# Cross attention with two buffers a head and softmax on pairs of tiles, and sums of squares taken tile by tile

### Which function is being tuned?

```
def rmsnorm(x, g):
    x32 = x.astype(jnp.float32)
    y = x32 * lax.rsqrt(jnp.mean(x32 * x32, axis=-1, keepdims=True) + RMS_EPS)
    return (y * g.astype(jnp.float32)).astype(x.dtype)
...
def memory_cross_attention(h, mem_n, wq, wkv, wo):
    B, S, _ = h.shape
    M = mem_n.shape[1]
    q = (h @ wq).reshape(B, S, XA_HEADS, XA_HD)
    kv = (mem_n @ wkv).reshape(B, M, 2, XA_HEADS, XA_HD)
    s = jnp.einsum('bshd,bmhd->bhsm', q, kv[:, :, 0]).astype(jnp.float32) * (XA_HD ** -0.5)
    p = jax.nn.softmax(s, axis=-1).astype(h.dtype)
    o = jnp.einsum('bhsm,bmhd->bshd', p, kv[:, :, 1]).reshape(B, S, XA_W)
    return o @ wo
...
        x = x + merged @ w_out[layer]
        x = x + memory_cross_attention(rmsnorm(x, xa_norm_g[layer]), rmsnorm(mem, mem_norm_g[layer]),
                                       xa_wq[layer], xa_wkv[layer], xa_wo[layer])
        h = rmsnorm(x, ffn_norm_g[layer])
        if layer % 2 == 0:
            x = x + swiglu(h, dense_w_gate_up[layer // 2], dense_w_down[layer // 2])
        else:
            x = x + moe_ffn(h, moe_router[layer // 2], moe_w_gate_up[layer // 2], moe_w_down[layer // 2])
    return rmsnorm(x, final_norm_g)
```

### What was edited?

- The heads of cross attention run one into the other: query, key, softmax and transposed tiles exist twice, the key unit comes ahead of the query unit (in the stream of weights too), and TensorE works on the query and key units of head h+2 around the transposes and the values of head h. Hand-written loops are unrolled.
- Score tiles go in pairs: one maximum, one reciprocal and one scaling for two tiles, and one copy for four transposes. The four maxima and sums of a head have columns of their own.
- The squares of X (and of the memory) are made tile by tile as the additions to X finish, and a matmul of ones for tile k is put behind the work of tile k+1. The table set is loaded ahead of it.
- The last norm's output is stored in four parts.

The diff, cut to its core:

```diff
@@ -291,12 +291,11 @@
         gu, low, hid = ([t[:, i * CAP:(i + 1) * CAP] for i in range(2)] for t in (tB, tD, tC))
         at[0] = 0
         xv = arena(2, XH * P)
-        xvh = arena(2, P)
-        xq = arena(SEQ)
-        xk = arena(MEM)
-        xp = arena(2, MEM)
-        xpT = arena(2, SEQ)
-        xst = arena(2, 4)
+        xq = [arena(SEQ) for _ in range(2)]
+        xk = [arena(MEM) for _ in range(2)]
+        xp = [arena(TT, MEM) for _ in range(2)]
+        xpT = [arena(2, SEQ) for _ in range(2)]
+        xmax, xsum = ([arena(TT) for _ in range(2)] for _ in range(2))
         gmem = tE[:, 0:KT]
...
@@ -353,6 +355,9 @@
 
         GB = (6, 7, 0, 1, 6, 7, 0, 1)
 
+        def squares(k, n=SEQ):
+            return (tA, tB if n == SEQ else tE)[k % 2][:, 0:n]
+
         def gate_slot(it, n, b):
             return (DN_AT + it * (DN_UNITS + FILL_UNITS) + DN_UNITS + 2 * n + b + (n >= 2)) % RING
 
@@ -416,9 +421,10 @@
             e = part(turns * 2 + 1)
             for v in (1, 2, 3, 0, *range(RING, FT)):
                 load(v % RING, ebase + e * PART_UNITS + 2 * FT + v)
-            sp.wait_ge(dve_sp, 1).then_inc(dve_sp, -1)
-            sp.dma_start(out_t, final).then_inc(store_out, 16)
-            sp.wait_ge(store_out, 16)
+            for k in range(0, KT, 2):
+                sp.wait_ge(dve_sp, 1).then_inc(dve_sp, -1)
+                sp.dma_start(out_t[:, k:k + 2, :], final[:, k:k + 2, :]).then_inc(store_out, 16)
+            sp.wait_ge(store_out, 16 * KT // 2)
 
 
...
+            def scatter(x, sums=False):
 
                 for f in range(KT):
                     b = 2 + f % 4
+                    if sums and f > 2:
+                        sum_tile(f - 3, 6)
                     if f % 4 == 0:
...
+            def sum_tile(k, b, n=SEQ):
+
+                pe.wait_ge(sq_full, 1).then_inc(sq_full, -1)
+                mm(ps[:, b, 0:n], C[:, C_ONE:C_ONE + P], squares(k, n),
+                   start=(k == 0), stop=(k == KT - 1)).then_inc(sq_free, 1)
...
+                    if n:
+                        sum_tile(n - 1, 4, MEM)
+                sum_tile(KT - 1, 4, MEM)
                 for b in range(2, 4):
                     take(b)
-                sumsq(MEM, 3)
                 pe.wait_ge(dve_pe, 1).then_inc(dve_pe, -1)
-                with pe.Fori(0, KT // RING):
-                    for s in range(RING):
-                        unit(s, s % 2, M_hi, M_lo).then_inc(to_dve, 1)
-
-                sumsq()
+                for u in range(KT):
+                    unit(u % RING, u % 2, M_hi, M_lo).then_inc(to_dve, 1)
+                    if u:
+                        sum_tile(u - 1, 2)
+
                 for u in range(4):
+                    if u == 1:
+                        sum_tile(KT - 1, 2)
                     pe.wait_ge(split_full[u], 1).then_inc(split_full[u], -1)
                     for t in range(2):
...
+                for b in range(2, 8):
+                    pe.sem_inc(acc_free[b], 1)
+
+                def keys(h):
+
+                    unit(2 * h % RING, 1, N_hi, N_lo, MEM).then_inc(to_dve, 1)
+
+                def queries(h):
+
+                    unit((2 * h + 1) % RING, 0, h_hi, h_lo, fresh=(h == 0)).then_inc(to_dve, 1)
+
+                def scores(h):
+
+                    pe.wait_ge(dve_pe, 2).then_inc(dve_pe, -2)
+                    for t in range(TT):
+                        if t % 2 == 0:
+                            take(2 + t // 2)
+                        last = mm(ps[:, 2 + t // 2, (t % 2) * MEM:(t % 2 + 1) * MEM], xq[h % 2][:, t * P:(t + 1) * P],
+                                  xk[h % 2], start=True, stop=True)
+                        if t % 2 == 1:
+                            last.then_inc(to_dve, 1)
+
+                def turn(h):
+
+                    for b in range(2):
+                        pe.wait_ge(dve_pe, 1).then_inc(dve_pe, -1)
+                        take(4 + b)
+                        for i in range(2):
+                            for k in range(2):
+                                last = nc.tensor.transpose(ps[:, 4 + b, k * MEM + i * P:k * MEM + (i + 1) * P],
+                                                           xp[h % 2][:, 2 * b + i, k * P:(k + 1) * P], ident)
+                        last.then_inc(to_act, 1)
+
+                def values(h):
+
+                    pe.wait_ge(act_pe, 2).then_inc(act_pe, -2)
+                    take(6 + h % 2)
+                    for k in range(2):
+                        last = mm(ps[:, 6 + h % 2, :], xv[:, k, h * P:(h + 1) * P], xpT[h % 2][:, k, :],
+                                  start=(k == 0), stop=(k == 1))
+                    last.then_inc(to_dve, 1)
+
+                keys(0)
+                queries(0)
                 pe.wait_ge(act_pe, 1).then_inc(act_pe, -1)
-                unit(0, 0, h_hi, h_lo, fresh=True).then_inc(to_dve, 1)
-                unit(1, 1, N_hi, N_lo, MEM).then_inc(to_dve, 1)
-
...
-                    head(True, (2 * h + 2) % RING)
-                head(False)
+                scores(0)
+                keys(1)
+                queries(1)
+                scores(1)
+                for h in range(XH - 2):
+                    keys(h + 2)
+                    turn(h)
+                    queries(h + 2)
+                    values(h)
+                    scores(h + 2)
+                for h in range(XH - 2, XH):
+                    turn(h)
+                for h in range(XH - 2, XH):
+                    values(h)
...
@@ -922,9 +970,13 @@
                             c = (j * 4 + k) * P
                             last = prod3(ps[:, (b, 2 + b)[j], :], w_hi[:, u, c:c + P], w_lo[:, u, c:c + P],
                                          B_hi[:, k, :], B_lo[:, k, :], k == 0, k == 3)
-                    last.then_inc(to_dve, 1)
-
-                sumsq()
+                        last.then_inc(to_dve, 1)
+                    if u:
+                        for j in range(2):
+                            sum_tile(2 * u - 2 + j, 4)
+                for j in range(2):
+                    sum_tile(KT - 2 + j, 4)
+
                 if lay % 2 == 0:
                     for part in range(DENSE_PARTS):
...
@@ -946,7 +998,9 @@
                                 if c == KT - 1 and k < FT - 1:
                                     last.then_inc(split_free[s], 1)
                             last.then_inc(to_dve, 1)
-                    sumsq()
+                            if part == DENSE_PARTS - 1 and d:
+                                sum_tile(d - 1, 2)
+                    sum_tile(KT - 1, 2)
                     continue
                 for k in range(KT):
                     pe.wait_ge(dve_pe, 1).then_inc(dve_pe, -1)
...
-                scatter(PT[1])
-                sumsq()
+                take(6)
+                scatter(PT[1], sums=True)
+                for k in range(KT - 3, KT):
+                    sum_tile(k, 6)
 
 
...
                     act.wait_ge(to_act, 1).then_inc(to_act, -1)
+                rsqrt(rinv[:, 0:n], ps[:, b, 0:n], 1.0 / D, act_dve)
+
+            def square(x, k, n=SEQ):
+
+                if k >= 2:
+                    act.wait_ge(sq_free, 1).then_inc(sq_free, -1)
+                fn(squares(k, n), x[:, k, :], ACT.Square, sq_full)
+
+            def tile_square(k):
+
+                act.wait_ge(x_act, 1).then_inc(x_act, -1)
+                square(X, k)
+
+            def root(b, n=SEQ):
+
+                act.wait_ge(sq_free, 2).then_inc(sq_free, -2)
                 rsqrt(rinv[:, 0:n], ps[:, b, 0:n], 1.0 / D, act_dve)
 
...
-                act.wait_ge(dve_act, 1).then_inc(dve_act, -1)
-                act.wait_ge(load_mem, 16).then_inc(load_mem, -16)
-                norm(memx, MEM, 3)
-                with act.Fori(0, KT // RING):
-                    for s in range(RING):
-                        high(s)
-                act.wait_ge(dve_act, 1).then_inc(dve_act, -1)
-
-                norm(X)
+                        if i == h == 0:
+                            act.wait_ge(load_mem, 16).then_inc(load_mem, -16)
+                        square(memx, 2 * i + h, MEM)
+                act.preload_act_table_set("natural_log_exp_and_others")
+                root(4, MEM)
+                for u in range(KT):
+                    tile_square(u)
+                    high(u % RING)
+                root(2)
                 for u in range(4):
...
-                for s in range(RING):
+                def exps(h):
+
+                    for b in range(2):
+                        act.wait_ge(dve_act, 1).then_inc(dve_act, -1)
+                        for t in (2 * b, 2 * b + 1):
+                            fn(xp[h % 2][:, t, :], ps[:, 2 + b, (t % 2) * MEM:(t % 2 + 1) * MEM], ACT.Exp,
+                               *((act_dve, acc_free[2 + b]) if t % 2 else ()), bias=xmax[h % 2][:, t:t + 1],
+                               scale=float(P) ** -0.5, accum_out=xsum[h % 2][:, t:t + 1])
+
+                def turned(h):
+
```

(179 more changed lines are left out.)

7 lines of the change are left out of this document (removed).

### What does the profiler show before the change?

The page is one execution under the profiler, slowest core; times in us unless marked ns, Lnnn a source line. Parts: engine busy times, 40 slices in busy tenths (PEclk is TensorE's granted clock), DMA queues, the critical chain, the costliest instruction groups (busy, mean ns, idle before and its releaser), DMA issues. The chain is left out here.

```text
span 3106.1 us, 54029 instructions
## 1 busy us (share of the span) xinstructions
PE 2634.4 (85%) x17712; PEld 2076.1 (67%) x17712; DVE 1474.1 (47%) x2156; ACT 968.5 (31%) x1411; POOL 704.0 (23%) x498
## 2 busy tenths in 40 slices
PE   3769889987769999966899999876789999999996
PEld 1537767765537788743476776654588888888884
DVE  4236566435223212133374754443256667666664
ACT  2114123223223223121231322232244445444452
POOL 1103121243213344321031312331111112111120
PEclk8879999998789999987899999987779999999998
DMA  3102111122112222211011112221035555554552
GB/s 129 41 1 69 31 60 50 56 81 75 48 41 75 83 94 95 75 48 34 14 62 43 62 36 76 81 69 41 28 102 173 174 173 189 184 176 164 171 190 75
DMA packets 72224, 269.17 MB, mean 87 GB/s; under 512 B 8224, under 2 KB 8480, under 8 KB 71328
## 3 DMA queue, kind: packets, MB, share of 16 engines
q1 hardware_dynamic: 71680, 263.77, 25.6%
q10 hardware_dynamic: 288, 2.10, 0.2%
HBM read 263.73 MB, written 2.10 MB: 86 GB/s over the span
## 5 line engine op out<-in xcount | busy, mean ns | idle before, releaser
L428 POOL TENSOR_TENSOR w_lo<-raw,w_hi 128x1024 fp32r<-128x1024 f32 x230 | 561.4, 2441 | 1657.2 <-POOLq L427 1657.2
L1040 ACT ACTIVATE w_hi<-raw 128x1024 fp32r<-128x1024 f32 x490 | 510.8, 1057 | 714.8 <-ACTq L1039 714.0
L487 PE MATMUL ps<-h_hi,w_lo 128*128 128x512 f32 x1152 | 487.8, 423 | 61.3 <-PEq L497 45.5
L488 PE MATMUL ps<-h_lo,w_hi 128*128 128x512 f32 x1152 | 468.3, 406 | 0.0
L489 PE MATMUL ps<-h_hi,w_hi 128*128 128x512 f32 x1152 | 467.1, 405 | 0.0
L1706 DVE TENSOR_TENSOR w_lo<-raw,w_hi 128x1024 fp32r<-128x1024 f32 x260 | 346.7, 1334 | 86.8 <-DVEq L1705 86.5
L520 PE MATMUL ps<-B_lo,w_hi 128*128 128x320 f32 x1232 | 335.8, 348 | 0.0
L487 PEld LDWEIGHTS ps<-h_hi,w_lo 128*128 128x128 f32 x1152 | 225.2, 195 | 137.4 <-issue 82.6
L519 PE MATMUL ps<-B_lo,w_lo 128*128 128x160 f32 x1232 | 301.3, 245 | 0.0
L489 PEld LDWEIGHTS ps<-h_hi,w_hi 128*128 128x128 f32 x1152 | 225.1, 195 | 56.0
L488 PEld LDWEIGHTS ps<-h_lo,w_hi 128*128 128x128 f32 x1152 | 226.0, 196 | 50.3 <-issue 1.0
(11 more groups left out here) (364 smaller groups left out, 4202.3 us busy)
## 6 DMA issues: line engine op xcount, KB each, us to landing
raw<-wst SPq DMA_DIRECT2D x490, 512.0 KB, 3.3
X<-x_t SPq DMA_DIRECT2D x1, 2048.0 KB, 13.7
AR<-mem_t ACTq DMA_DIRECT2D x2, 1024.0 KB, 4.9
out_t<-AR SPq DMA_DIRECT2D x1, 2048.0 KB, 6.3
C<-cst SPq DMA_DIRECT2D x1, 1773.5 KB, 7.5
wsmall<-wsm SPq DMA_DIRECT2D x1, 448.0 KB, 13.8
tD<-pos SPq DMA_DIRECT2D x1, 256.0 KB, 9.2
vecs<-vec SPq DMA_DIRECT2D x1, 99.0 KB, 13.6
```

Source lines behind the costliest of these rows:

```text
L428: nc.gpsimd.tensor_tensor(w_lo[:, s, :], raw[:, s, :], w_hi[:, s, :].bitcast(F32), ALU.subtract).then_inc(pool_own, 1)
L487: mm(acc, wlo, xhi, start=start, stop=False)
L488: mm(acc, whi, xlo, start=False, stop=False)
L1040: nc.scalar.activation(w_hi[:, s, :], raw[:, s, :], ACT.Copy).then_inc(to[s], 1)
```

### How fast was the old version?

| | before |
|---|---|
| measured time, median | 3107.55 us |
| the profiled execution: time, span | 3107.93 us, 3106.1 us |
| mean granted TensorE clock | 0.914 of full speed |
| TensorE busy | 2634.4 us, 85% |
| VectorE busy | 1474.1 us, 47% |
| ScalarE busy | 968.5 us, 31% |
| GpSimd busy | 704.0 us, 23% |
| cross attention, first scores to the last head's output | 790 to 887 us, and 2090 to 2187 us |
| table load to root of the norm after W_out, layer 0 | 739.46 to 753.21 us |

### Did it help?

Run time went down by 5.0%.

The kernel after takes 2951.22 us (median of 2948.74 and 2953.70) against 3107.55 us: 156.3 us less, a ratio of 0.9497 with a 95% interval of 0.9456 to 0.9538. The prediction was 2972 us with a range of 2950 to 3000, so the time lies just inside the lower end of the range. The two runs are 5 us apart, and differences to this kernel of a few us say nothing.

What follows compares the result with a forecast made beforehand. Cross attention was taken to be bound by TensorE waiting for small VectorE and ScalarE chains. Savings of 2 x (48 + 4.5 + 6 + 4) + 4.5 + 10 = 139.5 us, less a few for hops, gave 2972 us, range 2950 to 3000.

Steps and rivals of the forecast that it cites:

- sum of 139.5 us saved: Whole kernel: 2 x (48 + 4.5 + 6 + 4) + 4.5 + 10 us, a few taken off for hops.
- That TensorE waits for the softmax while no engine is full, and becomes the limit: Cross attention: a 27.0 us head has TensorE busy only 17.5 us, waiting for its softmax; afterwards TensorE should be the limit.
- running heads one into the other: Cross attention: two heads of 13.5 us, some 12 us of start and 11 us of last softmax make 50 us.
- 13.5 us a head: Cross attention afterwards: query unit 5.6 us at full clock, key unit half that, scores, transposes and values 1.7 us each.
- 45 us saved between the first scores and the last output: Cross attention, each layer: the 97 us from first scores to last head become 50 us, taken as 45 us saved.
- 3 us for a faster start of the output projection: Cross attention, each layer: the projection starts at a higher clock than after the stretch at 0.50, saving 3 us more.
- 54 us were counted in each layer from root to root: Cross attention, each layer: 48 us for heads and projection start, plus 6 us for the norm after the projection.
- Sums of squares: Norms: table load and eight squares leave the path; sums cost about 0.9 us each; about 3.5 us of tail stay.
- For memory with W_out 8.5 us a layer were counted: Early squares in each layer: 4.5 us saved after W_out and 4 us for the memory.
- For the norm behind the projection 6 us were counted: Early squares after cross attention's output projection: 6 us saved in each layer.
- The end: Last stage: VectorE paces scatter, so sums hide and 7 us are saved; the store in four parts saves 3.
- The dense layer's sum of squares: Norm after the dense layer: early squares save 4.5 us, counted once.

### Why was the prediction right in its direction and short of the size?

**The main cause.** In cross attention TensorE stood waiting for small VectorE and ScalarE steps; in a head of layer 0 the change cut these waits from 9.5 to 2.3 us, and the granted clock rose from 0.75 to 0.90 (1.00 in layer 1). The kernel went from 3107.55 to 2951.22 us, 156.3 us less. Cross attention gave 56.4 us of it in layer 0 and 59.3 us in layer 1, measured from the root of the norm before it to the root of the norm behind it. That holds three things: the heads, the way to the first head, and the norm behind the output projection. Two of the waits of the heads were put back. A variant that finishes each head before the next takes 2949.5 us; when it copies the next head's query and key tiles only at a head's end, it takes 2980.1 us (30.6 us more), and with the softmax tile by tile instead of in pairs as well, 3011.4 us (31.3 us more again). The tile-by-tile softmax alone makes 2983.8 us of the 2951.2 us of the kernel after (32.6 us).

**The sum as a whole.** The forecast was 2972 us with a range of 2950 to 3000, from a sum of 139.5 us saved. The measured time is just inside the range, and not because every term was right. In the profiled executions the span fell by 159.2 us, 19.7 more than the sum: cross attention with its projection and norm gave 115.7 us where 108 were counted, the mixer, memory and W_out 26.4 where 17 were, the dense layer nothing where 4.5 were, the end 9.2 where 10 were, and the experts 8.0 where nothing was.

**That TensorE waits for the softmax while no engine is full, and becomes the limit: right.** After the change it is busy 14.07 of 15.52 us in a head of layer 1, at full clock.

**That this comes from running heads one into the other: wrong as a reason.** The prediction did not separate overlap, pairs and the order of the copies, and counted two overlapped heads of 13.5 us. With each head finished before the next and the pairs kept, the kernel took 2949.5 us, the same as 2951.2 within the spread of its runs. The next head's key and query units already cover the softmax of the pairs.

**13.5 us a head and 45 us saved between the first scores and the last output: mis-sized.** As the work of a head at full clock 13.5 us is near: the variant that goes head by head takes 14.7 us, 1.7 of them waiting. What was left out are the waits and the clock. A head took 15.5 us at full clock and 17.1 to 17.4 us where the clock was 0.90, and that stretch shrank by 36.6 us in layer 0 (100.6 to 64.0). The transposes wait 1.5 to 2.3 us a head, and the last two heads stand with little beside them: the clock was 0.60 between 812 and 822 us.

**3 us for a faster start of the output projection: not there.** The stretch ahead of it did get faster, but the first 10 us of the projection ran at 0.83 before and after:

```profile
890.50:900.50 10.00, 10.00 (x36) 8.00 (x37) 1.37 (x2) 1.06 (x1) 1.11 (x1) 0.83 0.00 0
829.50:839.50 10.00, 9.96 (x36) 8.02 (x37) 1.37 (x2) 1.31 (x3) 0.00 (x0) 0.83 0.00 1
```

**The step that was missing.** Nothing was counted for the way from the norm's root to the first scores, and it shrank by 13.7 us in layer 0 (36.0 to 22.4). The change also moved TensorE's wait for the copied value tiles behind the first key and query units, so these units run inside the norm's chain. With that wait moved back ahead of them the kernel took 2972.2 us, 21.0 us more, and the way from the root to the first Exp grew by 9.9 and 10.0 us in the two layers. It is luck that this omission and the optimistic terms of the heads and of the projection nearly cancel: 54 us were counted in each layer from root to root, and 56.4 and 59.3 came.

**Sums of squares: right in kind, with one cause overlooked and one term wrong.** The prediction counted that a sum costs TensorE 0.9 us where it is the limit (0.85 measured) and that 3.5 us stay from the last addition to the root (5.8 measured). With all squares behind the last addition again the kernel took 2987.5 us: they are worth 36.2 us. For memory with W_out 8.5 us a layer were counted. From one table load of the mixer to that root the change saved 11.5 us in layer 0 and 13.7 in layer 1 (142.1 us before and 128.4 after), but with the squares put back only 7.8 and 9.4 us return. The other 3.7 and 4.3 us come, as far as the traces show, from VectorE's new order, which scales a memory tile ahead of the addition to X and no longer between the last addition and the norm. For the norm behind the projection 6 us were counted; with the squares put back, the way from the last Exp to that root grew by about 6 us in both layers. The table load that left the path took 1.28 us. The Trainium skill, page "ScalarE: Activation LUTs", section "What ACT_TABLE_LOAD costs", has about 1283 ns for the load itself. The trace agrees.

**The end: the sums do not hide.** The prediction took the last eight additions to X to be paced by VectorE. Before, they followed each other at 1.04 us; after, once TensorE has the sums between its own matmuls for them, at 1.78 us, and VectorE waits ahead of each:

```profile
3070.68 0.69 DVE L1826 TENSOR_TENSOR X<-X,ps 128x512 f32<-128x512 f32 x1 [0.35 <-DVEq L1825]
2925.45 0.69 DVE L1952 TENSOR_TENSOR X<-X,ps 128x512 f32<-128x512 f32 x1 [1.10 <-DVEq L1951]
```

So 6.0 us were saved up to the last root and not 7; the last multiplications with the store in four parts gave 3.2 us where 3 were counted.

**The dense layer's sum of squares: the gain was given back.** The stretch to its root was 5.9 us shorter, and layer 1's first stage then took 5.9 us longer. ScalarE's timeline after that root:

```profile
1265.90 0.63 ACT L1067 ACTIVATE rinv<-rinv 128x512 f32<-128x512 f32 x1
1266.88 2.95 ACT L1112 ACTIVATE w_hi<-raw 128x1024 fp32r<-128x1024 f32 x3 [0.35 <-ACTq L1111]
1269.73 0.61 ACT L1067 ACTIVATE h_hi<-tB 128x512 fp32r<-128x512 f32 x1
```

Three weight copies, which before had been made ahead of the squares, now stand between the root and the first tile of h, and TensorE starts 5.1 us after the root instead of 3.4. The rest follows from the same copies: GpSimd makes the low parts of these weights beside the norm, and VectorE's instructions for h grow from 0.75 and 0.68 us (the first two lines, the kernel before, GpSimd idle) to 2.52 and 2.85 us (the other four, the kernel after):

```profile
1343.82 0.75 DVE L1323 SCALAR_TENSOR_TENSOR tB<-X,vecs,rinv 128x512 f32<-128x512 f32 x1 [0.59 <-DVEq L1305]
1344.49 0.68 DVE L1329 TENSOR_TENSOR h_lo<-tC,h_hi 128x512 fp32r<-128x512 f32 x1
1271.54 2.52 DVE L1420 SCALAR_TENSOR_TENSOR tB<-X,vecs,rinv 128x512 f32<-128x512 f32 x1 [0.24 <-DVEq L1402]
1273.98 2.85 DVE L1426 TENSOR_TENSOR h_lo<-tC,h_hi 128x512 fp32r<-128x512 f32 x1
1270.89 2.62 POOL L434 TENSOR_TENSOR w_lo<-raw,w_hi 128x1024 fp32r<-128x1024 f32 x1 [0.43 <-POOLq L433]
1273.94 2.34 POOL L434 TENSOR_TENSOR w_lo<-raw,w_hi 128x1024 fp32r<-128x1024 f32 x1 [0.43 <-POOLq L433]
```

TensorE waits 3.9 us more for its second tile of h. The variant with all squares behind the last addition lies 19.8 us behind the kernel after at the dense layer's root and only 14.0 us at the first table load of layer 1's mixer (1489.8 against 1475.8 us): there, too, 5.8 us are lost on that way. The prediction had counted 4.5 us as kept.

**What was not predicted at all.** The experts, whose code is unchanged, took 8.0 us less in the profiled execution (833.0 to 825.1 us), at a granted clock of 0.96 instead of 0.95. In the six variants, which have the same code there, that stretch took 825.5 to 829.1 us, so up to about 4 of the 8 us are the spread between executions. Moving back all that was tried (30.6 + 31.3 + 21.0 + 36.2) makes 119 of the 156 us, if they add. Of the other 37 us, 8.0 us are VectorE's order ahead of the norm after W_out and 3.2 us the last multiplications and the store, as the traces show them; the rest was not isolated.

### What carries over to other kernels?

When several engines pass small tiles to and fro, look for the waits of the engine that should be the limit and name what each waits for. Here fewer and larger steps, and copies made before the end of a head, were worth some 31 us each. A deeper pipeline over heads added nothing to them, where a block of independent matmuls already stood ahead of the transposes; the place of that block was not tested by itself. Try the cheap orders first. In front of a wait, put the work that doesn't need it: one line was worth 21 us. When a reduction moves ahead of its stage's end, check what else in that engine's queue now stands behind it, and what the other engines then do at the same time.

### What was not expected of the hardware?

In these runs a wait of TensorE often cost more than its own length, through the granted clock. The variants do nearly the same matmuls in a head:

| variant | TensorE waits, us a head | granted clock | pitch, us |
|---|---|---|---|
| head by head, pairs | 1.7 | 1.00 | 14.7 |
| the kernel after, layer 1 | 1.5 to 2.3 | 1.00 | 15.5 |
| the kernel after, layer 0 | 1.8 to 2.3 | 0.90 | 17.1 to 17.4 |
| head by head, pairs, copies at the head's end | 5.6 | 0.92 | 20.5 |
| two heads in flight, single tiles | 2.5 to 4.0 | 0.83 to 0.84 | 20.2 to 20.7 |
| head by head, copies at the end, single tiles | 7.3 | 0.86 | 23.8 |
| the kernel before | 9.5 | 0.75 to 0.82 | 27.0 |

Moving the copies to the head's end added 3.9 us of waiting and 5.8 us of pitch. The clock is not a function of the waits' sum alone: 2.5 to 4.0 us of them went with 0.83 and 5.6 us with 0.92, and the kernel after ran the same heads at 0.90 in layer 0 and at 1.00 in layer 1. The steps can be seen in single matmuls: after the 10.9 us of idle time in the kernel before, the 512-column matmuls took 0.63 to 0.76 us and started 0.43 us apart, and from 779.4 us on they took 0.39 us and started 0.23 us apart. The Trainium skill, page "TensorE: Matmul & The Clock Gate", section "What's actually happening", says that the clock has two levels, 1.2 and 2.4 GHz, set by how busy the engine has recently been. The trace agrees, with matmuls that start 0.43 or 0.23 us apart, and by that rule the granted clocks between the two levels are means over a stretch.

A VectorE instruction that took 0.7 us by itself took 2.5 to 2.9 us when GpSimd was making the low part of a weight at the same time. In the norm at the start of layer 1 that cost TensorE 3.9 us of waiting.
